# Fourier mixing from half of the cosines and sines, and feature tiles by 512-column products summed by VectorE

## The edit

Four parts, in both layers.

- The table of the product over the tokens holds 129 cosine and 127 sine columns instead of 256 and 256. The product over the head dimension makes an even part (129 columns) and an odd part (127 columns) side by side. ScalarE copies the odd part out of PSUM; VectorE adds and subtracts the two to get the whole 256 columns, in SBUF.
- The high and low parts of the Fourier piece are made from that tile, one slot (high) and two slots (low) later in the order of the splits than before.
- A feature tile is made by products of w_hi with the high and the low part of the input side by side (512 columns) and of w_lo with the high part (256 columns), in a whole bank. VectorE sums the two halves of the bank, before it splits the slot three behind; ScalarE's copy of two tiles goes. TensorE waits for the sums of the slot two behind.
- In layer 1 the load of the third expert slot waits for the low part of the Fourier piece as well, since the whole tile lies in its place.

```diff
-        cs = in_late(0, 0, NT, 2 * SEQ)
+        cs = in_late(0, 0, NT, SEQ)
+        EVEN, ODD = SEQ // 2 + 1, SEQ // 2 - 1
...
+        odd = sg[:, SEQ:SEQ + AT * ODD].rearrange("p (g s) -> p g s", g=AT)
+        whole = dft1[1].rearrange("p (g s) -> p g s", g=AT)
...
-        FEAT_BANK = [pG, pU, pY0, pY1, pG]
+        FEAT_TILES_AT = [[pG, pU], [pY0, pY1], [pG, pU], [pY0, pY1], [pG]]
...
                 elif place == 2:
                     sp.wait_ge(g_turned, 2 * DEPTH)
+                    sp.wait_ge(mixlo_ready, (3 + CT) * (DEPTH - 1) + 1)
...
-                    i = n - f - SPLIT
-                    if 0 <= i < MIX_IN_FEAT:
-                        act.wait_ge(slots_used, f + i + 1)
-                        w = min(2, FEAT_TILES - 2 * i)
-                        act.activation(feat[:, 2 * i:2 * i + w, :],
-                                       FEAT_BANK[i][:, 0:w * SEQ].rearrange("p (f s) -> p f s", f=w),
-                                       ACT.Copy).then_inc(feat_ready, 1)
                     if n == f + 4:
                         act.wait_ge(dft2_done, layer + 1)
-                        act.activation(mixT_hi[:, 0:AT, :], pS[0][:, :].rearrange("p (k s) -> p k s", k=AT),
-                                       ACT.Copy).then_inc(mixhi_ready, 1)
+                        act.activation(odd, pS[0][:, :].rearrange("p (g s) -> p g s", g=AT)[:, :, EVEN:SEQ],
+                                       ACT.Copy).then_inc(odd_ready, 1)
+                    if n == f + 5:
+                        act.wait_ge(whole_ready, 3 * layer + 3)
+                        act.activation(mixT_hi[:, 0:AT, :], whole, ACT.Copy).then_inc(mixhi_ready, 1)
...
                 for n in range(b + 2, b + MIX_SLOTS + 1):
+                    i = n - f - SPLIT
+                    if 0 <= i < MIX_IN_FEAT:
+                        dve.wait_ge(slots_used, f + i + 1)
+                        for ft, bank in enumerate(FEAT_TILES_AT[i]):
+                            last = dve.tensor_reduce(feat[:, 2 * i + ft, :],
+                                                     bank[:, :].rearrange("p (a s) -> p s a", a=2), AX.X, ALU.add)
+                        last.then_inc(feat_ready, 1)
                     if n == f + MIX_IN_FEAT - 1:
                         split_half(n)
                     else:
...
-                            dve.tensor_copy(dft1[g], pS[g][:, :]).then_inc(dft1_ready, 1)
+                            dve.tensor_copy(dft1[g][:, 0:SEQ], pS[g][:, 0:SEQ]).then_inc(dft1_ready, 1)
                     if n == f + 4:
-                        mix_lo_of(mixT_lo[:, 0:AT, :], pS[0][:, :].rearrange("p (k s) -> p k s", k=AT),
-                                  mixT_hi[:, 0:AT, :], pieces + 1)
+                        even = pS[0][:, :].rearrange("p (g s) -> p g s", g=AT)
+                        dve.wait_ge(odd_ready, layer + 1)
+                        dve.tensor_tensor(whole[:, :, 1:EVEN - 1], even[:, :, 1:EVEN - 1], odd,
+                                          ALU.add).then_inc(whole_ready, 1)
+                        dve.tensor_tensor(whole[:, :, SEQ - 1:EVEN - 1:-1], even[:, :, 1:EVEN - 1], odd,
+                                          ALU.subtract).then_inc(whole_ready, 1)
+                        dve.tensor_copy(whole[:, :, 0:EVEN:EVEN - 1],
+                                        even[:, :, 0:EVEN:EVEN - 1]).then_inc(whole_ready, 1)
...
                     if n == f + 6:
+                        mix_lo_of(mixT_lo[:, 0:AT, :], whole, mixT_hi[:, 0:AT, :], pieces + 1)
...
                 for k in range(KT):
-                    last = product(dst, eight_k(slot_hi(n), width)[:, k, col:col + P],
-                                   eight_k(slot_lo(n), width)[:, k, col:col + P], xT_hi[:, :, k, :],
-                                   xT_lo[:, :, k, :],
-                                   k == 0, k == KT - 1)
+                    hi = eight_k(slot_hi(n), width)[:, k, col:col + P]
+                    lo = eight_k(slot_lo(n), width)[:, k, col:col + P]
+                    end = k == KT - 1
+                    if end:
+                        pe.matmul(dst[:, 0:SEQ], lo, xT_hi[:, :, k, :], start=False, stop=False)
+                    last = pe.matmul(dst[:, :], hi, xT_both[:, :, k, :], start=k == 0, stop=end)
+                    if not end:
+                        pe.matmul(dst[:, 0:SEQ], lo, xT_hi[:, :, k, :], start=False, stop=False)
...
-                    if i == 4:
-                        pe.wait_ge(feat_ready, MIX_IN_FEAT * layer + 1)
+                    if i >= 2:
+                        pe.wait_ge(feat_ready, MIX_IN_FEAT * layer + i - 1)
...
-                                last = pe.matmul(pS[g][:, :], a_sb[:, t, g * P:(g + 1) * P], cs[:, t, :],
+                                last = pe.matmul(pS[g][:, 0:SEQ], a_sb[:, t, g * P:(g + 1) * P], cs[:, t, :],
                                                  start=t == 0, stop=t == NT - 1)
...
-                            for part in range(2):
-                                last = pe.matmul(pS[0][:, g * SEQ:(g + 1) * SEQ], bd[:, part, :],
-                                                 dft1[g][:, part * SEQ:(part + 1) * SEQ],
-                                                 start=part == 0, stop=part == 1)
+                            for part, cols in enumerate((slice(0, EVEN), slice(EVEN, SEQ))):
+                                last = pe.matmul(pS[0][:, g * SEQ + cols.start:g * SEQ + cols.stop], bd[:, part, :],
+                                                 dft1[g][:, cols], start=True, stop=True)
...
                             if k == 2:
-                                pe.wait_ge(mixlo_ready, pieces + 1)
+                                pe.wait_ge(whole_ready, 3 * layer + 3)
...
-                pe.wait_ge(feat_ready, MIX_IN_FEAT * layer + 3)
+                pe.wait_ge(feat_ready, MIX_IN_FEAT * layer + 4)
```

More of the change, by code:

```diff
@@ L217, in hybrid_encoder @@
         a_ready, uv_ready, feat_ready = sem("a_ready"), sem("uv_ready"), sem("feat_ready")
+        odd_ready, whole_ready = sem("odd_ready"), sem("whole_ready")
         dft1_done, dft1_ready, dft2_done = sem("dft1_done"), sem("dft1_ready"), sem("dft2_done")
@@ L1319, in mix @@
                         pe.wait_ge(wsT_ready, 1)
-                    if i == 4:
-                        pe.wait_ge(feat_ready, MIX_IN_FEAT * layer + 1)
+                    if i >= 2:
+                        pe.wait_ge(feat_ready, MIX_IN_FEAT * layer + i - 1)
                     for ft in range(tiles):
-                        last = feature_tile(FEAT_BANK[i][:, ft * SEQ:(ft + 1) * SEQ], n, ft * P, tiles * P)
+                        last = feature_tile(FEAT_TILES_AT[i][ft], n, ft * P, tiles * P)
                     last.then_inc(slots_used, 1)
@@ L1385, in up_slot @@
                 for ft, dst in enumerate(tiles):
[L1386 to L1396, removed]
+                    last = feature_tile(dst, n, ft * P)
                 last.then_inc(slots_used, 1)
@@ L1606, in dft_tables @@
     angle = 2 * np.pi * (np.outer(s, s) % seq) / seq
-    over_seq = np.concatenate([np.cos(angle), np.sin(angle)], axis=1).astype(np.float32)
+    half = seq // 2
+    over_seq = np.concatenate([np.cos(angle[:, :half + 1]), np.sin(angle[:, 1:half])], axis=1).astype(np.float32)
     d = np.arange(head)
```

## The program it belongs to

```python
def hybrid_mixer(h, w_in, vg, vb, ws, bs, cw, w_out):
    p = h @ w_in                                   # (256 tokens, 2176 features), from 1024
    a = p[..., :W_A].reshape(bn, s, 4, 64)         # W_A = 256
    a = jnp.fft.fftn(a, axes=(1, 3), norm='ortho').real
    uv = jax.nn.gelu(p[..., OFF_B:OFF_C])
    u, v = uv[..., :W_B], uv[..., W_B:]            # W_B = 384
    v = layernorm(v, vg, vb).reshape(bn, s // 128, 128, 6, 64)
    z = jnp.einsum('hpq,bcqhd->bcphd', ws, v) + bs[None, None, :, :, None]
    g = u * z.reshape(bn, s, W_B)
    pc = p[..., OFF_C:]
    b_gate, c_gate, xc = pc[..., :W_C], pc[..., W_C:2 * W_C], pc[..., 2 * W_C:]   # W_C = 384
    y = b_gate * depthwise_conv_centred(c_gate * xc, cw)
    return jnp.concatenate([a, g, y], axis=-1) @ w_out
```

## The kernel as it stood

| | before |
|---|---|
| time, median of 3 runs | 1345.66 us (1344.26 to 1346.56) |
| the profiled execution: its time, its span | 1344.27 us, 1342.4 us |
| TensorE (PE) busy | 1327.3 us (99%) |
| VectorE (DVE) busy | 1100.0 us (82%) |
| ScalarE (ACT) busy | 894.2 us (67%) |
| DMA | 442.69 MB, mean 330 GB/s |

### Its profile

The page is one execution under the profiler, slowest core; times in us unless marked ns, Lnnn a source line. Parts: engine busy times, 40 slices in busy tenths (PEclk is TensorE's granted clock), DMA queues, the critical chain, the costliest instruction groups (busy, mean ns, idle before and its releaser), DMA issues.

```text
span 1342.4 us, 17609 instructions
## 1 busy us (share of the span) xinstructions
PE 1327.3 (99%) x6498; PEld 1116.5 (83%) x6498; DVE 1100.0 (82%) x812; ACT 894.2 (67%) x678; POOL 25.2 (2%) x36
## 2 busy tenths in 40 slices
PE   8999999999999999999999999999999999999997
PEld 7988888878888888888888888888888888888885
DVE  5577666665779888888988888898988889898997
ACT  6354444454467778778777877877787777777774
POOL 1100000000010000000000000000000000000020
PEclk9999999999999999999999999999999999999998
DMA  9958777541989999999999999999999999999960
GB/s 334 319 182 267 250 252 254 187 153 63 371 337 408 390 372 395 381 375 373 401 365 379 394 379 374 374 410 373 361 391 385 374 371 411 364 385 378 377 247 34
DMA packets 160278, 442.69 MB, mean 330 GB/s; under 512 B 7520, under 2 KB 52832, under 8 KB 160240
## 3 DMA queue, kind: packets, MB, share of 16 engines
q1 hardware_dynamic: 158224, 435.84, 87.5%
q0 software_dynamic: 2016, 6.34, 1.4%
HBM read 424.85 MB, written 17.30 MB: 329 GB/s over the span
## 4 chain that ended last, share of the span: by engine, by line
PE 97%; DVE 1%; DMA 1%; issue 0%; ACT 0%; DVEq 0%; SPq 0%
PE pS L1230 10%; PE pS L1232 10%; PE pS L1231 10%; PE pY L1230 8%; PE pY L1232 8%; PE pY L1231 8%; PE pU L1230 5%; PE pU L1231 5%; PE pU L1232 5%; PE pG L1232 5%; PE pG L1230 5%; PE pG L1231 5%; PE pY L1392 3%; PE pS L1512 2%; PE pU L1392 2%; PE pG L1392 1%
## 5 line engine op out<-in xcount | busy, mean ns | idle before, releaser
L778 DVE TENSOR_TENSOR w_lo<-raw,w_hi 128x2048 fp32r<-128x2048 f32 x201 | 459.3, 2290 | 116.8 <-ACT w_hi L547 116.1
L547 ACT ACTIVATE w_hi<-raw 128x2048 fp32r<-128x2048 f32 x201 | 385.2, 1917 | 169.7 <-PE pS L1232 71.8
L778 DVE TENSOR_TENSOR w_lo<-late,w_hi 128x2048 fp32r<-128x2048 f32 x144 | 330.1, 2292 | 53.2 <-ACT w_hi L547 52.2
L547 ACT ACTIVATE w_hi<-late 128x2048 fp32r<-128x2048 f32 x144 | 276.3, 1919 | 88.6 <-PE pY L1232 44.2
L1230 PE MATMUL pS<-w_hi,xT 128*128 128x512 f32 x444 | 173.1, 390 | 0.0
L1232 PE MATMUL pS<-w_hi,xT 128*128 128x512 f32 x444 | 172.9, 389 | 0.0
L1231 PE MATMUL pS<-w_lo,xT 128*128 128x512 f32 x444 | 172.8, 389 | 0.0
L1230 PE MATMUL pY<-w_hi,hT_hi 128*128 128x512 f32 x384 | 150.3, 391 | 0.0
L1232 PE MATMUL pY<-w_hi,hT_lo 128*128 128x512 f32 x384 | 149.6, 390 | 0.0
L1231 PE MATMUL pY<-w_lo,hT_hi 128*128 128x512 f32 x384 | 149.5, 389 | 0.0
L778 DVE TENSOR_TENSOR w_lo<-late_mix,w_hi 128x2048 fp32r<-128x2048 f32 x48 | 110.0, 2292 | 12.8 <-ACT w_hi L547 11.8
(11 more groups left out here) (319 smaller groups left out, 1974.2 us busy)
## 6 DMA issues: line engine op xcount, KB each, us to landing
raw<-in_moe_w_gate_dram SPq DMA_DIRECT2D x64, 1024.0 KB, 7.0
late<-in_moe_w_up_dram SPq DMA_DIRECT2D x64, 1024.0 KB, 7.0
raw<-in_moe_w_down_dram SPq DMA_DIRECT2D x56, 1024.0 KB, 7.2
late<-in_moe_w_gate_dram SPq DMA_DIRECT2D x40, 1024.0 KB, 6.9
late<-in_moe_w_down_dram SPq DMA_DIRECT2D x40, 1024.0 KB, 6.4
raw<-in_moe_w_up_dram SPq DMA_DIRECT2D x24, 1024.0 KB, 7.5
late_mix<-in_moe_w_up_dram SPq DMA_DIRECT2D x24, 1024.0 KB, 6.8
raw<-in_w_in_dram SPq DMA_DIRECT2D x16, 1024.0 KB, 7.0
```

Source lines behind the costliest of these rows:

```text
L547: act.activation(slot_hi(n), slot_raw(n), ACT.Copy).then_inc(hi_ready, 1)
L778: dve.tensor_tensor(slot_lo(n), slot_raw(n), slot_hi(n).bitcast(F32), ALU.subtract).then_inc(lo_ready, 1)
```

## On the chip

About level: a run takes 0.41% more time than it did.

The changed kernel took 1350.94 us, median of 6 runs (1349.34 to 1351.97), against 1345.61 us (1344.26 to 1346.56) for the kernel before. The ratio is 1.0041, 95% interval 1.0031 to 1.0051: 0.41% slower. A later comparison gave 1.0049 (1.0032 to 1.0066). The profiled execution took 1349.34 us and spans 1347.6 us, 5.2 us more than that of before.

The account below looks back on a forecast made before the run. TensorE was taken to bound both mixing stages, saving 2.9 us a layer if nothing waits. VectorE's order brings waits, leaving layer 0 0.9 us and layer 1 0.4 us slower: +1.3 us, no change, 1347.0 us, between 1343.8 and 1349.2.

Parts of the forecast that it names:

- The gain of the shorter products, 2.9 us a layer if nothing waits: TensorE, each layer: first Fourier product gains 1.7 us, second 0.75, feature steps 0.4; 5.7 us in two layers.
- The saving of the first product is lost in a wait of about 2 us at the second: Layer 0, second Fourier product: VectorE's copies ready at about 51.4, TensorE there at 49.4, so it waits 2 us.
- A wait of 1.65 us at the first output product: First output product, at 70.65: low part of the Fourier piece, behind VectorE's split, ready only at 72.3; wait 1.65 us.
- Layer 0 ends some 0.9 us later, layer 1 loses some 0.4: Net of savings and waits per layer; layer 1's norm is done 0.5 us earlier against TensorE; sum +1.3 us.
- The slower side, by loads for the experts that start later: Third expert slot's load, 3 us later in layer 1, delays loads until TensorE waits: about 1350 us; slower chance 0.10.
- The range, 1343.8 to 1349.2: Whole kernel: band around 1347.0 us, chance 0.80 within 0.2%, 0.10 faster and 0.10 slower by over 0.2%.

## Looking back

### Why the prediction failed

The forecast was 1347.0 us, no change; the kernel took 1350.9 against 1345.6 and is 0.41% slower. The main cause is that VectorE, which works in program order, now delivers two pieces too late for TensorE: the copies of the first Fourier product and the low part of the Fourier piece. TensorE stands for 3.7 us at the first and 3.3 us at the second over the two layers, and the longest of these waits costs another 1.6 us because its clock falls to half behind it. With VectorE's first two sums of feature tiles moved behind the copies, and the low part moved ahead of the split that it had stood behind, and all work kept, the kernel took 1344.3 us, ratio 0.9994 (0.9985 to 1.0003) to the kernel before: the whole loss was gone.

Step by step:

- **The gain of the shorter products, 2.9 us a layer if nothing waits.** Right in kind, a little too large: the first Fourier product's row went from 3.60 to 1.89 us, but from its start to the start of the next work it took 3.04 us before and 1.54 after, a saving of 1.5 where 1.7 was forecast. By the same measure the second went from 1.54 to 0.91, 0.6 saved where 0.75 was forecast, and a feature step from 0.36 to 0.35, as forecast. That weight loads set the second one's pace was not tested. With both of VectorE's steps moved, the two layers' mixing took 3.8 us less than before, with 1.1 us of waits at the second product left: 4.9 us where 5.7 was forecast.
- **The saving of the first product is lost in a wait of about 2 us at the second.** Right: 2.19 us in layer 0 and 1.55 in layer 1. The reason held too: two sums of tiles (0.68 us each) had come ahead of a split of 2.28 us and the copies. With the sums behind the copies the waits fell to 0.95 and 0.39 us.
- **A wait of 1.65 us at the first output product.** Right: 1.61 and 1.65 us. The low part stood behind a split that could not start before ScalarE's rounding was done. With it ahead of the split both waits were gone. The forecast gave 72.3 us for the end of the low part and the trace has 74.26 (1.26 of the difference is the later start), but the wait didn't hang on that: the split waits for a slot that TensorE frees, and with everything 2.4 us earlier (the sums moved) the wait was 1.61 us again. The Trainium skill's page PSUM — Partial Sum Buffer (section "Engine vs sequencer instructions") says that the queues of ScalarE and VectorE are strict FIFO; the trace agrees, since VectorE sat idle for 0.72 us ahead of that split while the low part's inputs had been ready for over 6 us.
- **Layer 0 ends some 0.9 us later, layer 1 loses some 0.4.** Here is the step that failed. From layer 0's first sum into the residual to layer 1's it took 0.4 us more than before (273.73 against 273.29), as forecast, but from the layer norm's statistics to the first sum in layer 0 it took 2.6 us more (51.3 against 48.7). The sum priced the wait of 2 us, but took every product behind it at full speed. In two profiles of the changed kernel the granted clock fell to half (0.50 and 0.51) behind the wait of 2.2 us; in the first of them six feature steps took 3.7 instead of 2.1 us. With small products put into that wait, and the second Fourier product no earlier, the clock stayed full and the way to the first output product was 1.6 us shorter: 2.6 - 1.6 = 1.0, where the forecast had 0.9.
- **The end of the kernel had no term.** From the issue of the output's store to the end it took 5.5 us in both profiles of the changed kernel and 4.6 in both of before: 0.9 us that no step spoke of. Its cause is not shown. The same stretch took 6.1 us in the kernel with both of VectorE's steps moved, which takes back 1.5 of the 3.8 us that its mixing stages gain.
- **The slower side, by loads for the experts that start later.** The load of the third expert slot was issued 6.8 us later (348.06 against 341.28), where TensorE's first output product started 4.2 us later, and cost nothing: from layer 1's first sum into the residual to the store's issue it took 974.6 us in both kernels. The slower outcome came by another way than the one that was named.
- **The range, 1343.8 to 1349.2.** The measured time is 4.0 us above the forecast: 1.6 for the half clock, 0.9 for the end, and about 1.4 us that no profile shows. In full, the profiles account for 2.6 + 0.4 + 0.9 = 3.9 us; the medians differ by 5.3. The changed kernel's mean granted clock is 0.994 in six of its ten executions, and 0.995 or 0.996 in the four that took least (1348.6 to 1350.8 us, the profiled ones among them); with the kernel before it is 0.995 to 0.998. With small products in the waits at the second Fourier product, and nothing else changed, it was 0.995 to 0.998 again, and on average 0.002 above the changed kernel's. As an estimate, 0.002 of 1350 us is 5.4 us at the half clock and costs 2.7 us, of which the profile shows 1.6. So the rest is probably more time at the half clock, brought by the same waits, in executions of which there is no profile; that is argued from means with three digits, not shown.

### What to carry to other kernels

When work moves to an engine that runs in program order, list what stands behind its place and who waits for each, and give each new step a place where that engine is idle or nobody waits: two moves in program order turned a loss of 5 us into none here. When a forecast contains a new wait of TensorE, price the wait and the products behind it, since the clock may be at half there: here 2.2 us of wait brought 1.6 us of slow products. Nine small products in that wait gave the 1.6 us back. A gain of 3 us in 1345 is of the size of what the start of the span varied by from execution to execution (2.4 us) and the end from program to program (1.9 us), so compare marks inside the trace, not the profiled spans.

### What the runs showed of the hardware that was not expected

- A single wait of 2.2 us was followed by 3 to 4 us at a lower clock in all three profiles that had it: two of the changed kernel (0.50 from 54 to 56 us in the first, 0.51 from 52 to 54 in the second), and one with only the low part moved (0.50 from 54 to 56). Waits of 0.4, 0.7, 0.95, 1.55 and 1.6 us at the Fourier and output products were followed by none, and neither was the wait that small products filled.
- The clock's fall at 12 to 16 us of the span comes and goes with the same program: granted clock 1.00 in one profile of the changed kernel and 0.60 in the other, and work at the layer norm is 1.1 us later with it (42.45 against 41.37). It goes with TensorE's wait for the second half of what the first norm writes (hn). The two profiles of the changed kernel, the one with the fall first:

```profile
10.32 1.32 PE L1292 MATMUL pS<-ident,hn 128*128 128x128 f32 x8 [1.62 <-DVE hn L799]
```

```profile
10.46 1.32 PE L1292 MATMUL pS<-ident,hn 128*128 128x128 f32 x8 [1.26 <-DVE hn L799]
```

In all four profiles with the fall this wait was 1.6 us, in the four without it 1.05 to 1.32; a second wait of 0.8 to 1.1 us follows in all eight. No run changed this wait, so that it is the cause is not shown. The 33 runs of the kernel before that were made together lie in three groups, 1344.2 to 1344.8 us at a mean clock of 0.997 to 0.998, 1345.1 to 1345.8 at 0.996 or 0.997, and 1346.5 to 1347.1 at 0.995. That the groups come from the start's falls is likely but not shown: the two profiles of this kernel, at 1344.27 and 1344.86 us, both had none.
- The last stretch, behind the issue of the same 1 MB store, took 4.6 us in the kernel before and 5.5 to 6.5 us in the changed kernel and its four variants (5.5 with the small products, 6.1 to 6.5 with steps of VectorE moved), and the same within 0.1 us in two profiles of one program.
